# VectorE selects a tile's blocks ahead of adding x to the output of the tile two back

**Profiler page.** One profiled execution on the slowest core, in us unless ns is written; L12 is line 12 of the kernel. 1 busy time (PEld: TensorE's weight loads), 2 busy tenths in 40 slices (PEclk: granted clock), 3 DMA queues, 4 the chain that ended last, 5 costly groups with the idle time before them and its releaser, 6 DMA issues.

```text
span 1467.4 us, 35536 instructions; the slowest of 8 cores (1460.5 to 1467.4 us)
## 1 busy us (share of the span) xinstructions
PE 1164.4 (79%) x10816; PEld 615.1 (42%) x10984; DVE 1017.6 (69%) x1700; ACT 1120.4 (76%) x1435; POOL 740.7 (50%) x899
## 2 busy tenths in 40 slices
PE   2776676766677767888889898988989889888896
PEld 1444454532333333434444444443434434445443
DVE  2666666328868888878777778695977949769601
ACT  2777774355567767788888889888898988889786
POOL 2468775577777658657564545452715327020200
PEclk9899997887788999999999999999999999999899
DMA  7577663320011010010000000101010010000001
GB/s 230 154 173 178 178 172 110 113 63 20 20 49 36 15 49 31 6 49 18 33 29 22 31 19 18 33 18 33 2 49 2 18 33 2 18 17 2 30 6 40
DMA packets 37763, 77.56 MB, mean 53 GB/s; under 512 B 6864, under 2 KB 16080, under 8 KB 37200
## 3 DMA queue, kind: packets, MB, share of 16 engines
q1 hardware_dynamic: 37584, 75.27, 18.2%
HBM read 66.87 MB, written 8.39 MB: 51 GB/s over the span
## 4 chain that ended last, share of the span: by engine, by line
PE 46%; ACT 17%; issue 13%; DVE 11%; POOL 6%; DMA 6%; ACTq 1%; SPq 0%; DVEq 0%; POOLq 0%
PE p_pp L710 24%; PE p_ff L710 12%; ACT s_ET L1036 8%; PE p_oo L710 7%; DVE s_junk L1457 5%; DMA s_wst<-wQ 3%; ACT s_RR L1036 2%; PE p_ff L713 2%; ACT s_xhb L1036 2%; POOL s_wQb L1629 2%; DMA s_xta<-x_all 2%; POOL s_ktmp2a L1636 1%; DVE s_kbufa L1256 1%; ACT s_junk L1036 1%; POOL s_ktmpb L1657 1%
## 5 line engine op out<-in xcount | busy, mean ns | idle before, releaser
L1036 ACT ACTIVATE s_ET<-p_pp 128x1024 bf16<-128x1024 f32 x644 | 645.5, 1028 | 115.8 <-PE p_pp L710 102.2
L1457 DVE TENSOR_SCALAR_CACHE_REDUCE s_junk<-s_SC,s_thr 128x512 uint8<-128x512 f32 (+14 forms) x165 | 429.7, 2604 | 18.0 <-DVE s_thr L1261 0.6
L710 PEld LDWEIGHTS p_oo<-s_Vaug,s_ET 128*128 128x128 bf16 x4960 | 230.9, 99 | 171.4 <-issue 58.6
L710 PE MATMUL p_oo<-s_Vaug,s_ET 128*128 128x65 bf16 x4960 | 259.2, 196 | 14.5 <-ACT s_OcmpA L1036 9.5
L710 PE MATMUL p_pp<-s_QMT,s_KT 128*128 128x512 bf16 x509 | 158.3, 387 | 31.8 <-ACT s_ET L1036 22.3
L710 PE MATMUL p_ff<-s_wQb,s_xhb 128*128 128x512 bf16 (+1 forms) x598 | 156.1, 373 | 33.0 <-ACT s_xhb L1036 19.4
L710 PE MATMUL p_pp<-s_i,s_negd 128*128 128x512 bf16 x497 | 160.6, 398 | 7.8 <-issue 7.3
L1657 POOL TENSOR_TENSOR s_OselA<-s_OselA,s_cfB 128x512 f32<-128x512 f32 x15 | 15.8, 1054 | 290.5 <-DVE s_SC L1402 204.3
L710 PE MATMUL p_pp<-s_QdT,s_KT 64*128 64x512 bf16 x544 | 110.0, 399 | 13.1 <-ACT s_RR L1036 4.0
L1261 DVE TENSOR_SCALAR s_thr<-s_thr,s_widths 128x1 f32<-128x1 f32 x330 | 80.5, 244 | 36.3 <-DVE s_junk L1457 0.5
L1256 DVE TENSOR_TENSOR s_xr<-p_ff,s_xr 128x512 f32<-128x512 f32 x32 | 21.9, 688 | 101.9 <-PE p_ff L710 101.9
(11 more groups left out here) (206 smaller groups left out, 2151.7 us busy)
## 6 DMA issues: line engine op xcount, KB each, us to landing
s_xta<-x_all SPq DMA_DIRECT2D x32, 512.0 KB, 5.4
s_wst<-wQ SPq DMA_DIRECT2D x32, 291.5 KB, 4.3
s_wst<-w SPq DMA_DIRECT2D x32, 256.0 KB, 3.8
s_xt<-x_own SPq DMA_DIRECT2D x16, 512.0 KB, 3.7
s_xr<-x_own SPq DMA_DIRECT2D x16, 512.0 KB, 3.6
y<-s_xr SPq DMA_DIRECT2D x15, 512.0 KB, 2.8
s_wst<-wO SPq DMA_DIRECT2D x16, 256.0 KB, 3.2
s_csa<-cs_all SPq DMA_DIRECT2D x32, 64.0 KB, 1.9
```

The lines of the kernel that those rows point to most:

```text
L710: return e.matmul(out, lhsT=lhsT, rhs=rhs, start=start, stop=stop, skip_group_check=True)
L1036: return e.activation(out=out, in_=in_, func=func, **kw)
L1457: e.tensor_scalar(out=junk8[:, 0:n], in0=SC[:, 0:n], scalar1=thr[:, 0:1], scalar2=None, op0=ALU.is_ge, op1=ALU.add, accum_out=thr[:, 1:2]) ...
```

**Starting point.**

| | before |
|---|---|
| time, median of 3 runs | 1467.67 us (1466.75 to 1469.01) |
| profiled execution, its own time | 1468.9 us |
| span of its slowest core | 1467.4 us (all cores 1460.5 to 1467.4) |
| PE busy | 1164.4 us, 79% |
| ACT busy | 1120.4 us, 76% |
| DVE busy | 1017.6 us, 69% |
| POOL busy | 740.7 us, 50% |
| the chain that ended last | PE 46%, ACT 17%, issue 13%, DVE 11%, POOL 6%, DMA 6% |

**Task.**

```
def hybrid_layer(x, ...):
    proj = rms_norm(x, norm_gain) @ w_in
    o_cmp, p_cmp = compressed_branch(qn, kc_cmp, vc_cmp)      # local part, "cmp"
    sel_idx = selection_indices(p_cmp)                        # 16 best blocks of 64 keys
    o_sel = selected_branch(qn, ks_r, vs, sel_idx)            # "sel"
    o_win = window_branch(qn, kw_r, vw)                       # local part, "win"
    o_nsa = (g_cmp * o_cmp + g_sel * o_sel + g_win * o_win) * silu(z_n)
    # indexer: score = sum_h w_h * relu(q_h . k), the best 256 keys of each query are attended
    o_dsa = dsa_branch(qd, kd, vd, qi_r, ki_r, wi) * silu(z_d)    # "dsa"
    return x + concat(o_nsa, o_dsa) @ w_out
```

**Change tried.** In the loop over tiles, from tile 5 on (`SUMS_FROM` is 6), `residual(i - 2)` moves from ahead of `global_factors` and `select` to between `select` and `local_factors`. Nothing else is changed.

```diff
             for i in range(NQ):
-                if i >= 2:
+                ahead = i + 1 >= SUMS_FROM
+                if i >= 2 and not ahead:
                     residual(i - 2)
                 if i >= 1:
                     global_factors(i - 1)
                 late = SELECT_LATE_FROM <= i and i + 1 < NQ
                 if not late:
                     select(i, SC)
+                    if ahead:
+                        residual(i - 2)
                     local_factors(i)
                 if i + 1 < NQ:
                     index_scores(i + 1)
```

**Forecast.** TensorE and ScalarE were taken to set the pace. New TensorE waits of 6.8 us, less about 0.3 us of ScalarE's work at each and 0.94 us in tile 5, left about 4.5 us: 1472.0 us, range 1467.0 to 1475.5.

**After the run.** Run time went up by 0.9%.

The changed kernel takes 1482.13 us (median of 4 runs, 1480.95 to 1484.07) against 1468.34 us for the kernel before in the same comparison: a ratio of 1.009, with a 95% interval of 1.0073 to 1.0107. It is slower by 0.9%, about 13.8 us. The prediction was slower by 4 us with a range up to 1475.5 us, so the side was right and the size far off. A few executions are some per cent slower, with cores of one die or both at a lower clock, whatever the kernel; the medians and ratios of this document are of the others.

The account below looks back on a forecast made before the run.

Parts of the forecast that it names:

- the reckoning: New wait per tile: `global_factors` to end of `select` 6.08 us, additions about 1.3 us, set against the first sum's start.
- The step from 6.8 to 4.5 us: 6.8 us of new TensorE waits, less ScalarE's work in hand and tile 5's 0.94 us, leaves about 4.5 us.
- the wait of 0.94 us in tile 5: TensorE's only wait on VectorE seen where the change acts, 0.94 us; claimed to go with the change.
- The 0.3 us of work in hand at each wait: ScalarE has about 0.3 us of work left at each new TensorE wait, lessening the loss.
- None of it lies on the path: VectorE's removed wait between residual halves, 1.63 us in tile 6, gains nothing: blocks needed later, score copies wait for TensorE.

**Why the prediction was right in its side and wrong in its size.**

**The main cause was named rightly.** I had said that the first sum of a tile takes the bank of `FF` that the second half of the output product held, so that TensorE stands until the additions behind `select` are done. This is the cause of the loss: with the new order kept and only that wait taken away (the additions didn't read the banks, so the output product was left out) the kernel took 1463.44 us, against 1482.13 us for the changed kernel and about 1468 us for the one before. On core 7 these waits are 11.4 us in seven tiles (4.11, 2.99, 2.12, 0.78, 0.47, 0.18 and 0.79 us).

**The waits were mis-sized, and they are the first step that failed.** The forecast had 1.7, 2.4, 1.2 and 1.5 us in tiles 5, 6, 7 and 10 and none elsewhere, 6.8 us in all, against 11.4 us on core 7. Against the forecast tile 5 has 2.4 us more, tile 6 has 0.6 more, tile 7 has 0.9 more, tile 10 has 1.0 less, and tiles 8, 13 and 14, which were put at nothing, have 1.75 us.

In tile 5 the reckoning took the 7.4 us of tile 6 from the end of the mask to the end of the additions, and it was 9.7 us. `select` now starts right behind the mask, while GpSimd still works on the queries of a later tile, and several of its small operations took longer. The timeline of VectorE in tile 5 of the changed kernel (core 7) has

```profile
577.07 1.31 DVE L1261 TENSOR_SCALAR s_negd<-s_SC,s_thr 128x1536 bf16<-128x1536 f32 x1 [0.18 <-PE p_pp L710]
...
578.67 0.86 DVE L1256 TENSOR_TENSOR s_cfB<-s_cfB,s_G 128x8 f32<-128x8 f32 x1
...
581.35 1.35 DVE L1256 TENSOR_TENSOR s_SC<-s_OcmpA,s_sm 128x512 f32<-128x512 f32 x1
...
584.01 0.88 DVE L1256 TENSOR_TENSOR s_imp<-s_imp,s_tab 128x128 f32<-128x128 f32 x1 [0.17 <-DVE s_imp L1267]
...
586.81 1.28 DVE L1256 TENSOR_TENSOR s_xr<-p_ff,s_xr 128x512 f32<-128x512 f32 x2
```

where the same three operations took 0.17, 0.69 and 0.29 us at their place in the kernel before: 1.9 us of the 2.3 us. That GpSimd is the reason was not tested by a run of its own.

In tile 8 the reckoning had `select` done 0.9 us ahead of the sum. It was made on core 4, where the clock had just fallen in the kernel before and the sum came late. On core 7 it had not, and the room between the mask and the sum was smaller (the kernel before; windows of core 4 and of core 7, in which the third figure from the end is the granted clock as a share of full speed, then the first addition and the first sum of tile 8 on core 7):

```profile
750.00:760.00 10.00, 7.80 (x66) 3.67 (x66) 9.44 (x11) 7.05 (x10) 6.11 (x6) 0.83 0.21 59
```

```profile
750.00:760.00 10.00, 8.13 (x81) 4.26 (x79) 9.23 (x13) 9.11 (x10) 8.35 (x10) 1.00 0.14 48
```

```profile
765.37 0.68 DVE L1256 TENSOR_TENSOR s_xr<-p_ff,s_xr 128x512 f32<-128x512 f32 x1
772.40 1.03 PE L710 MATMUL p_ff<-s_RR,s_signs 128*128 128x512 bf16 x4
```

With 6.4 us for `global_factors` and `select` and 1.3 us for the additions, the same reckoning ends at 773.1 us there, 0.7 us behind the sum; 0.78 us were measured. No operation of `select` was lengthened in that tile. Tile 10 is the opposite case: its wait was smaller than forecast because the clock had fallen in tile 9; with the shorter searches it was 2.5 us on the four cores where it had not.

**The step from 6.8 to 4.5 us failed, and the clock was put at nothing.** One part of the step held: the wait of 0.94 us in tile 5 went away (on core 1 ScalarE was 5.2 us late behind the first sum of tile 5, and 4.4 us from the end of that wait on). The 0.3 us of work in hand at each wait did not show. And a long wait cost more than itself. Behind the 2.99 us in tile 6 the granted clock was 0.78 in place of 1.00, and the work from the first sum to the transposes behind the last one took 14.2 us in place of 12.2 us; in tile 5, where it was 0.87, four matmuls of the sum took 1.86 us in place of 1.02. So tile 6 lost 5 us, where 2.4 us were forecast.

**Each wait delays the next tile's mask as well.** A late first sum makes late scores, and these a late search, a late mask and a late `select`. In tiles 5 to 7 VectorE's queue thereby became the path: in that stretch of the chain that ended last, the search passes have 18.5% in the changed kernel and are not among the largest lines in the kernel before (core 7). With one of 11 search passes left out for these tiles the kernel took 1472.98 us, and the three waits shrank from 9.2 us to 1.0 us. With the new order from tile 8 on only it took 1472.62 us, 0.35% above the kernel before by the ratio, so most of the loss lies in tiles 5 to 7, as forecast.

**"None of it lies on the path" was wrong too, on the other side.** I had said that the selected blocks are needed much later. This holds for tiles 5 to 14, but in tile 15, which has no scores to make for a next tile, TensorE transposes them at once: it waited 3.41 us for them in the kernel before, and the change gives 0.5 to 2.9 us back there, by core. Without the wait for the bank the new order is faster than the old, by 0.4% (ratio 0.996, interval 0.9938 to 0.9983). I had looked at tiles 5 to 12 for TensorE's waits on VectorE, and not at the last.

The sum on core 1, from the lag of ScalarE's instructions: 4.5 us in tile 5, 5.1 in tile 6, 2.0 in tile 7, 2.4 in tiles 8 to 14 together, less 2.8 us in tile 15, makes 11.2 us, by which its span grew. In the mean the spans of the cores grew by 14 us. The cores differ mostly behind tile 7, by where their clocks fell; no experiment held the clock fixed, so what its falls cost there is read from the traces alone.

**What to carry to other kernels.**

An operation that reads a buffer also frees it. Before moving it behind other work, look up who takes the buffer next and when, and compare this with the end of the moved operation in every stage, with durations taken where it will run. A wait on TensorE can cost nearly twice its length, since the clock may fall behind it (here 5.0 us for a wait of 2.99 us). A margin read on one core can owe itself to a fall of the clock there, and is worth reading on a second one. And where a loop runs over stages, its last pass has other neighbours and is to be read by itself.

**What the runs showed of the hardware.**

- **The clock behind a wait isn't given by the length of the wait.** On core 7 it fell to 0.87 behind 4.11 us (tile 5), to 0.78 behind 2.99 us (tile 6) and, with the shorter searches, to 0.72 behind 2.51 us (tile 10), and stayed at 1.00 behind 2.12 us (tile 7). But on cores 4 and 6 of the changed kernel it fell to 0.87 behind 1.68 and 1.69 us in tile 7. It also differed for one and the same wait: in tile 9, TensorE waited 1.9 us for ScalarE's read of the gate in both kernels, and the 10 us behind it had a clock of 1.00 before and 0.83 after the change (core 1), which cost 1.3 us (before, then changed; each time the matmul with its wait, then the window behind it, with the clock as the third figure from the end):

```profile
901.31 0.27 PE L713 MATMUL p_ff<-s_i,s_qirot 128*128 128x128 bf16 x2 [1.91 <-ACT s_xt L1036]
901.30:911.30 10.00, 9.75 (x95) 4.90 (x96) 9.45 (x10) 8.47 (x10) 0.00 (x0) 1.00 0.21 61
```

```profile
912.30 0.27 PE L713 MATMUL p_ff<-s_i,s_qirot 128*128 128x128 bf16 x2 [1.90 <-ACT s_xt L1036]
912.30:922.30 10.00, 9.93 (x82) 4.92 (x83) 9.44 (x10) 7.24 (x9) 0.00 (x0) 0.83 0.21 61
```

- **VectorE's operations on two inputs in SBUF took longer beside some of GpSimd's.** The product `s_cfB` took 0.86 us in place of 0.17 us and ended at 579.53, as a GpSimd product that ran from 577.51 to 579.50 ended. The Trainium skill, page "SBUF — State Buffer", section "Who interferes with whom", says that a VectorE instruction with two SBUF inputs contends with a GpSimd instruction that reads SBUF, and calls the ports that they share an exclusive lock. This row agrees. The addition `s_imp` fits less well: it took 0.88 us and ended at 584.89, while GpSimd's operation beside it ran from 583.64 to 586.49. In tile 8 the same addition took 0.29 us within a GpSimd operation of the same kind. These are rows of the changed kernel on core 7, GpSimd's in tile 5, then both of tile 8:

```profile
577.51 1.99 POOL L1660 TENSOR_TENSOR s_ktmpb<-s_kq,s_gcs 128x512 f32<-128x512 f32 x1
583.64 2.85 POOL L1667 TENSOR_SCALAR s_xhb<-s_xt,s_st1b 128x1024 bf16<-128x1024 f32 x1 [0.18 <-POOL s_st1b L1660]
```

```profile
778.38 3.22 POOL L1667 TENSOR_SCALAR s_xhb<-s_xt,s_st1b 128x1024 bf16<-128x1024 f32 x1 [0.17 <-POOL s_st1b L1660]
780.21 0.29 DVE L1256 TENSOR_TENSOR s_imp<-s_imp,s_tab 128x128 f32<-128x128 f32 x1 [0.17 <-DVE s_imp L1267]
```
